# Up pass of the expert layer: one of three fetched token blocks summed on VectorE, the other two fetched row by row in a ring of six

### What does this kernel compute?

```python
    def block(xb):                      # 128 tokens
        ...
        idx = i1 * PEER_KEYS + i2       # 8 heads x 16 = 128 experts a token
        g = jax.nn.softmax(cv, axis=-1)
        u = expert_down[idx]
        act = jax.nn.gelu(jnp.einsum('thkd,td->thk', u, xb).astype(jnp.float32), approximate=False)
        v = expert_up[idx]              # rows of 1024 floats
        return jnp.einsum('thk,thkd->td', (g * act).astype(xb.dtype), v)
```

### What does the change do?

Two of the three fetched blocks (NP = 2) stay on TensorE, but a fetch is now a single one of a ring of six, and TensorE takes one row tile (`row`) at a time, in two halves, after one of the slots 1 to 8 of a group, and in pairs in the second half of the first group. The third (OWN) is fetched with one token a partition: the c-th fetch brings the c-th chosen row of each of the 128 tokens, and VectorE multiplies it by that choice's coefficient (a scalar a partition) and adds it to `y_acc`, four times a group, with a ring of two. GpSimd's order of cuts and fetches is changed in all groups, and VectorE's order at the end too.

```diff
--- before.py
+++ after.py
@@ -2125,9 +2125,12 @@
     GROUPS = E1 // GT
     SLOTS = 2 * ND
     BANKS = SLOTS // 2
-    FINISH = (*range(NA - 1), *range(NA, TB - 2), NA - 1, TB - 2, TB - 1)
-    SETS = 2 if NA > 2 else 1
-    SPREADS = 2 * NA
+    NP = NA - 1
+    OWN = NA - 1
+    FINISH = (*range(NP - 1), OWN, *range(NA, TB - 2), NP - 1, TB - 2, TB - 1)
+    RING = 6
+    SPREADS = 2 * NP
+    RING_OWN = 2
     with ExitStack() as st:
         up_raw = m.sb(st, "up_raw", [P, 2, D])
         gu = m.sb(st, "gelu_in", [P, 2, TD])
         up_lo = m.sb(st, "up_lo", [P, 2, GT, D], F32R)
-        rows = m.sb(st, "up_rows", [P, SETS, 4, D])
+        rows = m.sb(st, "up_rows", [P, RING, D])
+        own_rows = m.sb(st, "up_own_rows", [P, RING_OWN, D])
         one_at = m.sb(st, "row_one_at_31", [P, 2 * QUADS])
         spread = m.sb(st, "row_spread", [P, SPREADS, 4, QUADS])
         coef = m.sb(st, "row_coef", [P, NA, P])
-        coef_t = m.sb(st, "row_coef_turned", [P, NA, P])
+        coef_t = m.sb(st, "row_coef_turned", [P, NP, P])
         ids_t = m.sb(st, "row_ids_turned", [P, NA, P], U32)
         acc = keep["y_acc"]
         x1 = up_raw
...
 
-                def fetch(n):
-                    a, i = divmod(n, QUADS)
-                    if n == 0:
+                def fetch(r):
+                    a, i = divmod(r // 4, QUADS)
+                    t = r % 4 * QUADS + i
+                    if r == 0:
                         pool.wait_ge(ids_ready, 1)
-                    if n >= SETS:
-                        pool.wait_ge(quad_done, n - SETS + 1)
-                    for j in range(4):
-                        t = j * QUADS + i
-                        pool.indirect_dma_start(out=rows[:, n % SETS, j, :], out_offset=None, in_=inp["peer_up"][0],
-                                                in_offset=bass.IndirectOffsetOnAxis(ap=ids_t[:, a, t:t + 1], axis=0)
-                                                ).then_inc(rows_loaded[n % SETS][j], 16)
+                    if r >= RING:
+                        pool.wait_ge(row_done, r - RING + 1)
+                    pool.indirect_dma_start(out=rows[:, r % RING, :], out_offset=None, in_=inp["peer_up"][0],
+                                            in_offset=bass.IndirectOffsetOnAxis(ap=ids_t[:, a, t:t + 1], axis=0)
+                                            ).then_inc(rows_loaded[r % RING], 16)
+
+                def fetch_own(c):
+
+                    if c == 0:
+                        pool.wait_ge(own_ids, 1)
+                    if c >= RING_OWN:
+                        pool.wait_ge(own_added, c - RING_OWN + 1)
+                    pool.indirect_dma_start(out=own_rows[:, c % RING_OWN, :], out_offset=None, in_=inp["peer_up"][0],
+                                            in_offset=bass.IndirectOffsetOnAxis(ap=ids_t[:, OWN, c:c + 1], axis=0)
+                                            ).then_inc(own_loaded[c % RING_OWN], 16)
 
                 def cut(g, j):
                     n, u = g * GT + j, j % 2
@@ -2212,29 +2227,34 @@
                     pool.tensor_tensor(up_lo[:, g % 2, j, :], up_raw[:, u], up_hi[:, g % 2, j, :].bitcast(F32),
                                        ALU.subtract).then_inc(up_lo_done, 1)
 
-                for n in range(SETS):
-                    fetch(n)
-                for j in range(GT):
-                    cut(0, j)
+                cut(0, 0)
+                cut(0, 1)
+                for r in range(4):
+                    fetch(r)
+                fetch_own(0)
+                cut(0, 2)
+                cut(0, 3)
+                for r in range(4, RING):
+                    fetch(r)
+                fetch_own(1)
                 for g in range(1, GROUPS):
-                    n = (g - 1) * NA + SETS
-                    cut(g, 0)
-                    fetch(n)
-                    cut(g, 1)
-                    cut(g, 2)
-                    if NA > 2:
-                        fetch(n + 1)
-                    cut(g, 3)
-                    fetch(n + NA - 1)
-                for n in range((GROUPS - 1) * NA + SETS, GROUPS * NA):
-                    fetch(n)
+                    r, c = (g - 1) * 4 * NP + RING, (g - 1) * GT + RING_OWN
+                    for j in range(GT):
+                        cut(g, j)
+                        fetch(r + 2 * j)
+                        fetch_own(c + j)
+                        fetch(r + 2 * j + 1)
+                for r in range((GROUPS - 1) * 4 * NP + RING, 4 * QUADS * NP):
+                    fetch(r)
+                for c in range((GROUPS - 1) * GT + RING_OWN, P):
+                    fetch_own(c)
 
             @block.scalar
             def _(act):
                 act.activation(coef[:], row_u[:], ACT.Gelu).then_inc(row_gelu, 1)
 
                 def keep_rows(a):
-                    act.wait_ge(quad_done, QUADS * (a + 1))
+                    act.wait_ge(row_done, P * (a + 1))
                     act.copy(acc[:, a, :], ps_r[:].rearrange("p a b -> p (a b)")).then_inc(rows_kept, 1)
 
                 for g in range(GROUPS):
                         if j == 1:
-                            for a in range(NA - 1):
-                                if (QUADS * (a + 1) - 1) // NA + 1 == g:
+                            for a in range(NP - 1):
+                                if (QUADS * (a + 1) - 1) // NP + 1 == g:
                                     keep_rows(a)
...
@@ -2271,12 +2293,13 @@
             @block.vector
             def _(dve):
                 dve.wait_ge(ids_turned, 1)
-                dve.tensor_copy(ids_t[:], ps_r[:, 0, 0:NA * P].rearrange("p (a t) -> p a t", t=P)).then_inc(ids_ready, 1)
+                dve.tensor_copy(ids_t[:, 0:NP], ps_r[:, 0, 0:NP * P].rearrange("p (a t) -> p a t", t=P)).then_inc(ids_ready, 1)
+                dve.tensor_copy(ids_t[:, OWN], row_f[:, OWN]).then_inc(own_ids, 1)
                 dve.tensor_scalar(one_at[:], iota[:, 0:2 * QUADS], float(QUADS - 1), None, ALU.is_equal).then_inc(one_at_ready, 1)
                 dve.wait_ge(row_gelu, 1)
                 dve.tensor_tensor(coef[:], coef[:], row_g[:], ALU.mult).then_inc(row_coef, 1)
                 dve.wait_ge(coef_turned, 1)
-                dve.tensor_copy(coef_t[:], ps_r[:, 1, 0:NA * P].rearrange("p (a t) -> p a t", t=P)
+                dve.tensor_copy(coef_t[:], ps_r[:, 1, 0:NP * P].rearrange("p (a t) -> p a t", t=P)
                                 ).then_inc(coef_t_ready, 1)
                 dve.wait_ge(coef_t_ready, 1)
                 dve.wait_ge(one_at_ready, 1)
@@ -2286,11 +2309,22 @@
                     a, i = divmod(n, QUADS)
                     col = coef_t[:, a].rearrange("p (j i) -> p j i", i=QUADS)[:, :, i:i + 1]
                     if n >= SPREADS:
-                        dve.wait_ge(quad_done, n - SPREADS + 1)
+                        dve.wait_ge(row_done, 4 * (n - SPREADS + 1))
                     dve.tensor_tensor(spread[:, n % SPREADS], col.to_broadcast([P, 4, QUADS]),
                                       one_at[:, QUADS - 1 - i:2 * QUADS - 1 - i].unsqueeze(1).to_broadcast([P, 4, QUADS]),
                                       ALU.mult
                                       ).then_inc(spread_ready, 1)
+
+                def add_own(c):
+
+                    dve.wait_ge(own_loaded[c % RING_OWN], 16 * (c // RING_OWN + 1))
+                    if c == 0:
+                        dve.tensor_scalar(acc[:, OWN, :], own_rows[:, 0, :], coef[:, OWN, 0:1], None, ALU.mult
+                                          ).then_inc(own_added, 1)
+                        return
+                    dve.wait_ge(own_added, c)
+                    dve.scalar_tensor_tensor(acc[:, OWN, :], own_rows[:, c % RING_OWN, :], coef[:, OWN, c:c + 1],
+                                             acc[:, OWN, :], ALU.mult, ALU.add).then_inc(own_added, 1)
 
                 def coefs(g, j):
                     n, v, u = g * GT + j, g % 2, j % 2
@@ -2314,12 +2348,14 @@
                 for g in range(GROUPS):
                     for j in range(GT):
                         coefs(g, j)
+                        if g:
+                            add_own((g - 1) * GT + j)
                         if g == 0:
                             continue
                         for s in range(j * SLOTS // GT, (j + 1) * SLOTS // GT):
                             add(g - 1, s)
-                    for q in range(NA):
-                        spread_rows(g * NA + q)
+                    for q in range(NP):
+                        spread_rows(g * NP + q)
 
                 def finish(i):
                     t = FINISH[i]
@@ -2333,9 +2369,11 @@
                     dve.tensor_tensor(acc[:, t, :], acc[:, t, :], x1[:, i % 2], ALU.add).then_inc(summed, 1)
 
                 done = 0
+                for j in range(GT):
+                    add_own((GROUPS - 1) * GT + j)
                 for s in range(SLOTS):
                     add(GROUPS - 1, s)
-                    while done < TB and FINISH[done] < NA - 1:
```

(46 more changed lines are left out.)

### Where does the old version spend its time?

The page is one execution under the profiler, slowest core; times in us unless marked ns, Lnnn a source line. Parts: engine busy times, 40 slices in busy tenths (PEclk is TensorE's granted clock), DMA queues, the critical chain, the costliest instruction groups (busy, mean ns, idle before and its releaser), DMA issues. The chain is left out here.

```text
span 4139.5 us, 58970 instructions
## 1 busy us (share of the span) xinstructions
PE 3899.4 (94%) x21728; PEld 3215.5 (78%) x21728; DVE 2544.7 (61%) x4787; ACT 1692.7 (41%) x3248; POOL 1793.9 (43%) x1275
## 2 busy tenths in 40 slices
PE   8899999989899969898999999999969999999998
PEld 4688888856677769888999899999947767777666
DVE  3455411148775326688999899987765555555555
ACT  2123343368422431126777777777512222222222
POOL 0333333359445112133333333345466666666664
PEclk9999999999999989999999999999989999999999
DMA  7222323358566332177888888899999989999997
GB/s 306 53 83 96 99 94 102 106 179 273 165 193 187 102 121 62 46 262 233 267 266 277 257 276 269 275 295 360 360 334 330 329 319 343 330 332 329 325 327 281
DMA packets 639576, 956.53 MB, mean 231 GB/s; under 512 B 198996, under 2 KB 416740, under 8 KB 638436
## 3 DMA queue, kind: packets, MB, share of 16 engines
q1 hardware_dynamic: 319492, 423.09, 31.2%
q0 software_dynamic: 110592, 402.70, 27.7%
q10 hardware_dynamic: 209248, 127.55, 9.9%
HBM read 807.33 MB, written 145.88 MB: 230 GB/s over the span
## 5 line engine op out<-in xcount | busy, mean ns | idle before, releaser
L1909 POOL DMA_INDIRECT down_rows<-in_peer_down_dram,row_ids x384 | 457.0, 1190 | 850.9 <-DVE row_u L2049 761.9
L1930 PE MATMUL p_u<-h2T_hi,downT_hi 128*128 128x320 f32 x2048 | 656.8, 321 | 11.4 <-ACT gelu_out L1980 11.4
L1930 PE MATMUL p_u<-h2T_lo,downT_hi 128*128 128x320 f32 x2048 | 636.8, 311 | 0.0
L1930 PE MATMUL p_u<-h2T_hi,downT_lo 128*128 128x320 f32 x2048 | 636.2, 311 | 0.0
L2049 DVE CUSTOM_DVE_ANT_0 gate_rows<-down_rows,x_tok_rows 128x1024 f32<-128x1024 f32 x384 | 469.2, 1222 | 86.1 <-DMA down_rows<-in_peer_down_dram,row_ids 69.2
L2205 POOL DMA_INDIRECT up_rows<-in_peer_up_dram,row_ids_turned x384 | 417.2, 1086 | 240.8 <-PE p_rows L2368 145.8
L2407 PE MATMUL p_y<-up_hi,coef_hi 128*128 128x512 f32 x1240 | 494.8, 399 | 1.1 <-DVE coef_lo L2302 1.1
L2407 PE MATMUL p_y<-up_lo,coef_hi 128*128 128x512 f32 x1240 | 485.5, 392 | 0.0
L2407 PE MATMUL p_y<-up_hi,coef_lo 128*128 128x512 f32 x1240 | 482.7, 389 | 0.0
L2312 DVE TENSOR_TENSOR y_acc<-p_y,y_acc 128x512 f32<-128x512 f32 x310 | 211.3, 690 | 372.9 <-PE p_y L2407 338.4
L517 PE MATMUL p<-hT_hi,w_hi 128*128 128x512 f32 x1024 | 405.1, 396 | 0.0
(11 more groups left out here) (351 smaller groups left out, 7918.6 us busy)
## 6 DMA issues: line engine op xcount, KB each, us to landing
down_raw<-in_peer_down_dram SPq DMA_DIRECT2D x128, 512.0 KB
up_raw<-in_peer_up_dram SPq DMA_DIRECT2D x128, 512.0 KB
scratch_gu<-gelu_out ACTq DMA_DIRECT2D x128, 320.0 KB
gelu_in<-scratch_gu SPq DMA_DIRECT2D x128, 320.0 KB
weights_in<-scratch_w SPq DMA_DIRECT2D x128, 320.0 KB
w_raw<-in_w_in_dram SPq DMA_DIRECT2D x64, 512.0 KB
w_ada_sb<-in_w_ada_dram SPq DMA_DIRECT2D x12, 2048.0 KB, 14.6
scratch_w<-weights_out ACTq DMA_DIRECT2D x40, 512.0 KB
```

What stands on the lines that cost most here:

```text
L1909: pool.indirect_dma_start(out=rows[:, c % RING, :], out_offset=None, in_=inp["peer_down"][0], in_offset=bass.IndirectOffsetOnAxis(ap=row_i ...
L1930: mm = pe.matmul(ps_u[half][:, 0:HD], d[:, n % 3, k, :], h2[h][:, k, half * HD:(half + 1) * HD], start=(j == 0), stop=(j == 3 * KD - 1))
```

### What were the times without the change?

| | us |
|---|---|
| median of 3 runs | 4144.43 |
| lowest, highest | 4143.16, 4147.24 |
| the profiled execution | 4141.22 |
| span in its profile | 4139.5 |
| TensorE busy, share of the span | 3899.4, 94% |
| VectorE busy | 2544.7, 61% |
| ScalarE busy | 1692.7, 41% |
| GpSimd busy | 1793.9, 43% |
| chain that ended last: large products of the up pass (L2407) | 21% |
| the same: products of the fetched rows (L2368) | 4% |

### What did the forecast say?

TensorE, 100% busy in the up pass, was taken as the limit: 4144 us before, plus 312 for single rows in place of quads, less 5 at the start, gives 4451; predicted 4450 us, range 4415 to 4480, chance of slower 0.96.

### What happened to the run time?

The kernel now needs 8.1% more time.

| | before | after |
|---|---|---|
| median of 4 runs, us | 4143.8 | 4482.65 |
| lowest to highest | 4140.9 to 4147.24 | 4480.27 to 4484.29 |
| span of the profiled execution | 4139.5 | 4482.6 |

The kernel became slower: ratio 1.0815, 95% interval 1.0798 to 1.0832, which is 339 us more. The prediction had 4450 us, 4415 to 4480.

What follows compares the result with a forecast made beforehand.

Steps and rivals of the forecast that it cites:

- TensorE is the limit: Up pass, steady part: TensorE 100% busy at clock 1.00, VectorE 54%, GpSimd 67%, DMA 0.91; TensorE's instruction stream sets the time.
- a lone row costs as much as a quad: TensorE, up pass: four records of one row on one quarter take 4 x 0.44 = 1.76 us, 1.95 with shape changes.
- 256 intervals in place of 96: TensorE, up pass: 256 single rows at 1.95 us (499 us) replace 96 quads (187 us), 312 us more.
- a row at a quarter of a quad's time (4082 us): TensorE rival: quarters do not overlap before either, a row costs 0.49 us, 125 us replaces 187; chance of faster 0.03.
- halves of a row that overlap (4235 us): TensorE, in-between case: a row's two halves overlap, a row costs about 1.1 us, about 4235 us; no own chance given.
- the price of one interval: TensorE, around one quad or single row: 1.95 us beyond the 0.22 us pitch, with 0.19 us for two shape changes.
- 5 us saved at the start: First group: first cuts moved ahead of the fetches give back about 5 of TensorE's 12 us wait for up_lo.
- VectorE and DMA have the room: Up pass: VectorE has room for 5.2 us more a group; DMA fetches as many bytes over a longer time.
- the 307 us forecast: Whole kernel: 312 us more for single rows less 5 us at the start, added to 4144 us.
- the addition of a fetched row on VectorE: VectorE, up pass: 128 added operations of about 1.29 us each, 5.2 us a group.

### Why the kernel got slower, and where the forecast fell short

In what follows a large product is one on the full width of TensorE, for the densely computed blocks; a group holds 120 of them, in ten slots. A row is what one fetched token needs: two products, four records in the trace. A quad is four rows, one in each quarter of the columns. An interval is a place between two large products where row products stand. The forecast was 4450 us and 4482.65 were measured, 33 us more and just above its range of 4415 to 4480.

**The main cause.** The row products have a stationary tile of 32 columns and use one quarter of TensorE's columns. Before, four tokens' rows, one in each quarter, stood together between two slots; the change put nearly each of 256 rows by itself between two slots of full-width products. A row alone takes as long as four rows over four quarters: 1.91 us for 4 records against 1.92 us for 16. So a group went from three intervals to eight, and from 33.56 to 44.00 us, 31 times 10.44 = 324 us of the measured 339. With the same kernel and its row products again in runs of four, the group took 31.48 us and the kernel 4098.6 us; with these runs directed to one quarter, all else kept, a run took 7.05 us in place of 1.94 and the kernel 4406 us. That isolates the overlap of the quarters as the cause.

The Trainium skill, "TensorEngine Tiling (Array Packing)", section "Tiling Modes", says that different tiles can load and multiply at the same time, and that a change of tiling mode drains the array. For the overlap the runs agree: 1.94 against 7.05 us. For the change of mode they show a price, some 0.37 us for each entry and exit together, worked out below, but not that a drain is what costs it.

**Right: TensorE is the limit, and a lone row costs as much as a quad.** The forecast took this from the 0.44 us of an fp32 record by itself, and expected 256 intervals in place of 96 (the trace has 252, as the eight rows of the first group stand in four pairs). Both the mechanism and the direction held. The two alternatives that it named, a row at a quarter of a quad's time (4082 us) and halves of a row that overlap (4235 us), did not occur: two records of each half, four in all, stand 0.43 us apart.

**Wrong: the price of one interval.** This is the step that failed most. The forecast took the gap between the two large products around a quad, less one pitch, as 1.95 us (2.18 less 0.22 is 1.96, a slip of under 2 us in the sum). The second large product after the gap comes later than usual too, 0.34 us after the first and not 0.23, and the next ones still at 0.24. The whole price has to be read from the group, and three kernels that differ in the number of intervals give it:

| intervals in a group | measured group, us | 27.3 + 2.09 per interval |
|---|---|---|
| 2 (runs of four) | 31.48 | 31.48 |
| 3 (before) | 33.56 | 33.57 |
| 8 (after) | 44.00 | 44.02 |

The 27.3 us are the 120 large products, 0.23 us each. The kernels before and after fix both numbers of the formula; the group with two intervals was forecast from them, at 31.5 us, ahead of its run. 2.09 us is four records one after the other, 1.72 us, and 0.37 us for the change of shape both ways, not 0.19. Over the 155 additional intervals of groups 1 to 31 that is 155 x 2.09 = 324 us, where 155 x 1.95 = 302 us was in the sum: 22 us short. This is the largest single term that was missed, and by itself it would have put the forecast at 4472 us.

**Missed: a stall in the middle.** The first of the two blocks of fetched rows on TensorE now ends at slot 8 of a group. ScalarE, in the middle of the casts for the next group, waits 28.6 us for that product in order to copy the block out (before, its longest wait for such a product was 9.1 us); its casts, and VectorE's part behind them, come late, and TensorE stops for 6.5 us. Its granted clock falls to half during this stop (0.89 over the first window below) and is still there for the first 4.4 us or so of work behind it. Windows of the kernel after (length, busy us and number of instructions of PE, PEld, DVE, ACT and POOL, granted clock, DMA share, GB/s) during the stop, behind it, and as the clock comes back:

```profile
3757.00:3763.00 6.00, 0.28 (x2) 0.00 (x0) 5.21 (x5) 1.67 (x2) 5.04 (x4) 0.89 0.93 322
3763.00:3768.00 5.00, 4.21 (x10) 3.34 (x11) 5.00 (x7) 0.00 (x0) 3.88 (x5) 0.50 1.00 360
3768.00:3773.00 5.00, 5.00 (x17) 2.69 (x17) 4.21 (x4) 1.69 (x2) 2.74 (x2) 0.95 1.00 392
```

```profile
3763.79 0.79 PE L2444 MATMUL p_y<-up_hi,coef_hi 128*128 128x512 f32 x1 [6.52 <-DVE coef_lo L2336]
3764.39 0.63 PE L2444 MATMUL p_y<-up_lo,coef_hi 128*128 128x512 f32 x1
3764.81 0.63 PE L2444 MATMUL p_y<-up_hi,coef_lo 128*128 128x512 f32 x1
```

The timeline of TensorE shows large products 0.42 to 0.43 us apart at granted clock 0.50, that is 1.2 GHz, where they are 0.23 apart at 2.4 GHz. The groups of 50.7 and 46.3 us hold 9.0 us more than two steady ones. With the copy moved from behind the second tile of the group to behind the fourth, both took 44.0 us and the kernel 4476.0 us.

**Wrong: 5 us saved at the start.** TensorE did start the first group sooner, 24.8 us after the end of the down pass (the stage ahead) and not 32.3. But the first group then lasted 49.5 us and not 41.9, with four pairs of rows in place of three quads and 11 us of waits for VectorE. From the end of the down pass to the start of the second group it is 74 us in both kernels. The sum had 5 us saved and 5 x 1.95 = 10 us added for this group, 5 us in all; these two traces show zero. That zero is itself uncertain: three variants of the kernel after in which TensorE and VectorE have the same code in the first group (row products in runs of four from the second group on; the copy two tiles later; all but one row of the block on VectorE left out) took 79.9, 81.8 and 79.0 us for the same stretch, so single traces differ by some 8 us here, and a loss of several us at the start is not ruled out.

**Right: VectorE and DMA have the room.** With 127 of the 128 additions and fetches left out, the kernel took 4483.95 us against 4482.65.

**Not explained: about 10 us ahead of the up pass.** The last product of the down pass starts at 3012.4 us in the trace before and at 3022.5 after. The down pass is the same code in both. Its length, from its first to its last product, was 1239.7 us before and 1248.5 after, and between 1241.0 and 1248.8 in the four variants of the kernel after that were traced, without an order by what was changed. One trace of each kernel can't tell whether this is scatter between executions or an effect of the program as a whole; it stays open.

The difference of the two spans, 343 us, is then: 324 us in the steady groups, 9 us in the stall, 10 us ahead of the pass, and nothing at the start and the end. Against the 307 us forecast, +22, +9, +10 and -5. The first two rest on many equal groups and on a run of their own; the other two rest on single traces and are as uncertain as said above.

### What carries over to other kernels?

Products of 32 columns are cheap only as a set that fills the quarters: count intervals between shapes, not products, and price an interval over a whole period of the loop, as the first products after it are late too. Finer fetches need not bring finer products: here single fetches in a ring of six with runs of four rows took 4098.6 us, single rows 4482.65 us. When work on an in-order engine depends on a point in another engine's loop, look where that point lies: the same copy cost nothing two tiles later.

### What did the runs show of the hardware?

The order in which the rows of a run are written made no difference to the overlap in the two orders that ran. Before, the quad takes the four quarters in turn for one half and then for the other. With the row products in runs of four the program has all four records of one row, then those of the next, and the 16 records took 1.94 us all the same. In the first group of the kernel after, a pair of rows, 8 records in that order, stands between large products 2.17 us apart, like one row alone:

```profile
3078.78 0.39 PE L2425 MATMUL p_y<-up_hi,coef_lo 128*128 128x512 f32 x1
3079.10 1.92 PE L2405 MATMUL p_rows<-up_rows,row_spread 128*32 128x512 f32 x8
3080.95 0.50 PE L2425 MATMUL p_y<-up_hi,coef_hi 128*128 128x512 f32 x1
```

If a row's first record had waited until the row ahead of it, in another quarter, had started its last, a pair would have needed 3 x 0.43 us more than a row alone. The Trainium skill, "TensorE: Matmul & The Clock Gate", section "Step-by-step: what each phase is for", says that matmuls stay in program order; for products in different quarters this measurement shows that later ones start alongside earlier ones that are not done, and the measurement decides.

VectorE's operations with two inputs in SBUF stretch while GpSimd works on elements. The low part of the coefficients (`coef_lo`, the value less its high part, 128x640) takes 0.82 us alone and 2.12 us beside a cut of GpSimd (the subtraction that makes `up_lo`) that itself took 2.92 us (kernel after):

```profile
3615.17 0.82 DVE L2336 TENSOR_TENSOR coef_lo<-gelu_in,coef_hi 128x640 fp32r<-128x640 f32 x1 [0.79 <-ACT coef_hi L2270]
...
3626.45 2.92 POOL L2227 TENSOR_TENSOR up_lo<-up_raw,up_hi 128x1024 fp32r<-128x1024 f32 x1 [5.67 <-ACT up_hi L2268]
...
3627.94 2.12 DVE L2336 TENSOR_TENSOR coef_lo<-gelu_in,coef_hi 128x640 fp32r<-128x640 f32 x1 [0.80 <-ACT coef_hi L2270]
```

Over the whole trace, the 95 of these operations that meet no cut of GpSimd took 0.82 to 0.83 us, and the 33 that meet one 2.1 to 3.7 us. VectorE's additions that read one of their inputs from PSUM took 0.69 us at the most, also the 62 that meet a cut.

The Trainium skill, "GPSIMD Engine Reference", section "Key points", says that GpSimd shares its SBUF interfaces with VectorE, with contention for VectorE instructions that have two SBUF inputs, as this one has; the trace agrees. So the addition of a fetched row on VectorE, forecast at 1.29 us, took 1.27 us at the least and 3.57 at the most. In the steady groups none of it was on the path: with 127 of the 128 additions and fetches left out a group still took 44.00 us.
